# Top-k threshold steps, sample counts and turned index keys moved between the engines of a decoder trunk

### Which function is being tuned?

```python
def dsa_select_attend(q, qi, wi, k, v, ki, q_pos, k_pos, topk, rel_bias):
    T = q.shape[0]
    causal = k_pos[None, :] <= q_pos[:, None]
    idx = jnp.einsum('thd,sd->ths', qi.astype(F32), ki.astype(F32))
    score = jnp.einsum('th,ths->ts', wi.astype(F32), jax.nn.relu(idx))
    score = jnp.where(causal, score, -jnp.inf)
    _, sel = lax.top_k(score, topk)
    ks = jnp.take(k, sel, axis=0).astype(F32)
    vs = jnp.take(v, sel, axis=0).astype(F32)
...
    p = jax.nn.softmax(logits, axis=-1)
    o = jnp.einsum('tgrk,tkgd->tgrd', p, vs)
```

### Which lines change?

Both threshold steps of VectorE's blocks run on GpSimd. The sample's count is taken over the first 1056 columns by ScalarE and over the other 1056 by VectorE, and GpSimd joins the two counts with one more step. The turned sample index keys go through the l ring and are copied out by ScalarE, at the front of the next slot. The sample's index scores take one matmul for each key tile, with the high and low parts of the query side by side, where they took two that accumulated; VectorE adds the parts with a reduction and frees the x ring behind it. The ring of normalised outputs has three buffers, where it had two.

```diff
--- before.py
+++ after.py
@@ -614,6 +614,7 @@
 KV_AT = SMASK_AT + 3
 KV_STEP = 7
 NKEY_S = SEQ + NS
+NKEY_A = NKEY_S // 2
 
 
 def gslot(n, it):
@@ -626,7 +627,8 @@
 
 
 def l_front(gs):
-    out = [("s1", j) for j in range(3) if gs == TURN_AT + j // 2]
+    out = [("i1", b) for b in seq_at(gs, IDX_AT + 1)]
+    out += [("s1", j) for j in range(3) if gs == TURN_AT + j // 2]
     out += [("mt",)] if gs == SMASK_AT + 1 else []
     out += [("k1a", b) for b in seq_at(gs, KV_AT, KV_STEP)]
     return out + [("k2", b) for b in seq_at(gs, KV_AT + 2, KV_STEP)]
@@ -637,7 +639,7 @@
 
 
 def x_end(gs):
-    return [("i1", b) for b in seq_at(gs, IDX_AT + 1)] + [("k1b", b) for b in seq_at(gs, KV_AT, KV_STEP)]
+    return [("k1b", b) for b in seq_at(gs, KV_AT, KV_STEP)]
 
 
 def l_slot(n, it):
@@ -728,7 +730,7 @@
         pe.wait_ge(*E.on(b, g))
         pb = k.ps[2 * (LPOS[u] % 2)].bitcast(BF16)
         for r in range(4):
-            last = pe.transpose(pb[:, r * 128:(r + 1) * 128], k.onat[BGPOS[b, g] % 2][:, r, :], k.identb[:])
+            last = pe.transpose(pb[:, r * 128:(r + 1) * 128], k.onat[BGPOS[b, g] % 3][:, r, :], k.identb[:])
         last.then_inc(*E.l_ps.up(*u))
 
     def values(u):
@@ -777,7 +779,7 @@
             pe.wait_ge(*E.s_nv(0))
             last = pe.transpose(k.ps[bank][0:NS, 0:NS], k.ISn[:].rearrange("p b t -> p (b t)"), k.identf[0:NS, 0:NS])
         else:
-            pe.wait_ge(*E.x_dv("i2", NSEQ - 1))
+            pe.wait_ge(*E.s_is(NSEQ - 1))
             for i in range(8):
                 last = pe.transpose(k.ps[bank + i // 4][0:NS, (i % 4) * 128:(i % 4 + 1) * 128], k.ISa[:, 8 * j + i, :, :].rearrange("p b t -> p (b t)"), k.identf)
         last.then_inc(*E.l_ps.up("s1", j))
@@ -788,21 +790,18 @@
             pe.transpose(k.ps[bank].bitcast(BF16)[:, c * NS:(c + 1) * NS], k.maskS[:, c * 128:(c + 1) * 128], k.identb[0:NS, 0:NS])
         pe.transpose(k.ps[bank + 1].bitcast(BF16)[0:NS, 0:NS], k.maskS[:, SEQ:T], k.identb[0:NS, 0:NS]).then_inc(*E.l_ps.up("mt"))
 
-    def index_turn(b):
-        x_free(("i1", b))
+    def index_turn(b, bank):
         pe.wait_ge(*E.s_lo(b))
         for c in range(16):
-            last = pe.transpose(k.ps[6 + c // 8].bitcast(BF16)[:, (c % 8) * 128:(c % 8 + 1) * 128], k.IB2[b % 2][:, c, :], k.identb[:])
-        last.then_inc(*E.x_ps.up("i1", b))
+            last = pe.transpose(k.ps[bank + c // 8].bitcast(BF16)[:, (c % 8) * 128:(c % 8 + 1) * 128], k.IB2[b % 2][:, c, :], k.identb[:])
+        last.then_inc(*E.l_ps.up("i1", b))
 
     def index_score(b):
         x_free(("i2", b))
-        pe.wait_ge(*E.x_dv("i1", b))
+        pe.wait_ge(*E.l_ev("i1", b))
         for c in range(17):
-            n = 128 if c < 16 else NS
             lh = k.ITK[b % 2][:, c, :] if c < 16 else k.NTK[:]
-            for part in range(2):
-                last = pe.matmul(k.ps[6][0:n, c * 16:c * 16 + 16], lhsT=lh, rhs=k.QS[:, part, :, 4 * b:4 * b + 4], start=(part == 0), stop=(part == 1))
+            last = pe.matmul(k.ps[6 + c // 16][:, c % 16 * 32:c % 16 * 32 + 32], lhsT=lh, rhs=k.QS[:, :, :, 4 * b:4 * b + 4], start=True, stop=True)
         last.then_inc(*E.x_ps.up("i2", b))
 
     def s_values(b):
@@ -827,6 +826,8 @@
             pe.wait_ge(*E.l_ev(*LSEQ[p - 2]))
         if u[0] == "a":
             logits(u)
+        elif u[0] == "i1":
+            index_turn(u[1], bank)
         elif u[0] == "k1a":
             k_turn(u[1], 0, bank).then_inc(*E.l_ps.up(*u))
         elif u[0] == "k2":
@@ -870,11 +871,8 @@
         for kind, u in slot_work(n, it):
             score(u) if kind == "s" else step(u)
         for u in x_end(gs):
-            if u[0] == "i1":
-                index_turn(u[1])
-            else:
-                x_free(u)
-                k_turn(u[1], 8, 6).then_inc(*E.x_ps.up(*u))
+            x_free(u)
+            k_turn(u[1], 8, 6).then_inc(*E.x_ps.up(*u))
     for b in PAIRS[NPH - 1]:
         mask_t(b)
     for u in attend_units(NPH - 1):
@@ -911,6 +909,11 @@
             nj = len(chunks(u))
             act.activation(out=k.pT[i % 3][:, 0:nj, :].rearrange("p j t -> p (j t)"), in_=k.psall[:, bank * 512:(bank + nj) * 512],
                            func=AF.Exp).then_inc(*E.l_ev.up(*u))
+        elif u[0] == "i1":
+            b = u[1]
+            if b >= 2:
+                act.wait_ge(*E.x_ps("i2", b - 2))
+            act.copy(out=k.ITK[b % 2][:].rearrange("p c t -> p (c t)"), in_=k.psall[:, bank * 512:(bank + 2) * 512].bitcast(BF16)).then_inc(*E.l_ev.up(*u))
         elif u[0] == "k1a":
             b = u[1]
             if b:
@@ -948,12 +951,12 @@
 
     def s_count(it):
         act.wait_ge(*(E.s_mid(it - 1) if it else E.s_mid0(0)))
-        act.activation(out=k.maskS[:], in_=k.accS[:], func=AF.Sign, bias=k.sb_mid[:], scale=-1.0, accum_out=k.sb_cnt[:]).then_inc(*E.s_cnt.up(it))
+        act.activation(out=k.maskS[:, 0:NKEY_A], in_=k.accS[:, 0:NKEY_A], func=AF.Sign, bias=k.sb_mid[:], scale=-1.0, accum_out=k.sb_cnt[:]).then_inc(*E.s_cnt.up(it))
 
     def index_high(b):
         act.wait_ge(*E.s_ig[b % 2](b))
         if b >= 2:
-            act.wait_ge(*E.x_ps("i1", b - 2))
+            act.wait_ge(*E.l_ps("i1", b - 2))
         act.copy(out=k.IB2[b % 2][:, :, 0:64], in_=k.IG[b % 2][:]).then_inc(*E.s_hi.up(b))
 
     for n in range(2):
@@ -990,16 +993,16 @@
         g.wait_ge(*ch.now())
         g.tensor_scalar(out=k.b_mid[:, s:s + 1], in0=k.b_wh[:, s, 0:1], scalar1=k.b_lo[:, s:s + 1], scalar2=None, op0=ALU.add).then_inc(*E.r_mid.up(b))
 
-    def bisect(n, it):
-        b = PAIRS[n][0]
+    def bisect(n, it, i):
+        b = PAIRS[n][i]
         s, N = slot_of(b), 128 * (b + 1)
-        g.wait_ge(*E.c_cnt[0](n, it))
-        g.tensor_scalar(out=k.b_st[:, s:s + 1], in0=k.b_cnt[:, s:s + 1], scalar1=N - 510.5, scalar2=k.b_wh[:, s, it:it + 1],
-                        op0=ALU.is_le, op1=ALU.mult).then_inc(*ch.up())
+        g.wait_ge(*E.c_cnt[i](n, it))
+        g.tensor_scalar(out=k.b_st[:, s:s + 1], in0=k.b_cnt[:, s:s + 1], scalar1=N - 510.5 if i == 0 else 255.5, scalar2=k.b_wh[:, s, it:it + 1],
+                        op0=ALU.is_le if i == 0 else ALU.is_ge, op1=ALU.mult).then_inc(*ch.up())
         g.wait_ge(*ch.now())
         back = it + 1 if it + 1 < NBIS else it
         g.tensor_scalar(out=k.b_mid[:, s:s + 1], in0=k.b_st[:, s:s + 1], scalar1=k.b_mid[:, s:s + 1], scalar2=k.b_wh[:, s, back:back + 1],
-                        op0=ALU.add, op1=ALU.subtract).then_inc(*E.c_mid[0].up(n, it))
+                        op0=ALU.add, op1=ALU.subtract).then_inc(*E.c_mid[i].up(n, it))
 
     def s_range_small():
         g.wait_ge(*E.s_rg(0))
@@ -1011,7 +1014,10 @@
 
     def s_bisect(it):
         g.wait_ge(*E.s_cnt(it))
-        g.tensor_scalar(out=k.sb_st[:], in0=k.sb_cnt[:], scalar1=NKEY_S - 510.5, scalar2=k.sb_wh[:, it:it + 1],
+        g.wait_ge(*E.s_cnd(it))
+        g.tensor_scalar(out=k.sb_cnd[:], in0=k.sb_cnd[:], scalar1=-2.0, scalar2=k.sb_cnt[:], op0=ALU.mult, op1=ALU.add).then_inc(*ch.up())
+        g.wait_ge(*ch.now())
+        g.tensor_scalar(out=k.sb_st[:], in0=k.sb_cnd[:], scalar1=NKEY_A - 510.5, scalar2=k.sb_wh[:, it:it + 1],
                         op0=ALU.is_le, op1=ALU.mult).then_inc(*ch.up())
         g.wait_ge(*ch.now())
         back = it + 1 if it + 1 < NBIS else it
@@ -1042,7 +1048,8 @@
         range_small(b)
     for n, it in SLOTS:
         gs = gslot(n, it)
-        bisect(n, it)
+        bisect(n, it, 0)
+        bisect(n, it, 1)
         if gs == SBIS_AT - 1:
             s_range_small()
         if 0 <= gs - SBIS_AT < NBIS:
@@ -1051,7 +1058,7 @@
             if b + 2 < NSEQ:
                 gather_index(b + 2)
         if gs == TURN_AT:
-            g.wait_ge(*E.x_dv("i2", NSEQ - 1))
+            g.wait_ge(*E.x_ps("i2", NSEQ - 1))
             gather_k(0)
             gather_k(1)
             gather_v(0)
@@ -1116,18 +1123,10 @@
         v.tensor_scalar(out=k.junk[1][:, 0:N], in0=k.acc[s][:, 0:N], scalar1=k.b_mid[:, s:s + 1], scalar2=0.0,
                         op0=ALU.is_ge, op1=ALU.add, accum_out=k.b_cnt[:, s:s + 1]).then_inc(*E.c_cnt[1].up(n, it))
 
-    def flag(n, it):
-        s = slot_of(PAIRS[n][1])
-        v.wait_ge(*E.c_cnt[1](n, it))
-        v.tensor_scalar(out=k.b_st[:, s:s + 1], in0=k.b_cnt[:, s:s + 1], scalar1=255.5, scalar2=k.b_wh[:, s, it:it + 1],
-                        op0=ALU.is_ge, op1=ALU.mult).then_inc(*E.c_flag.up(n, it))
-
-    def move(n, it):
-        s = slot_of(PAIRS[n][1])
-        v.wait_ge(*E.c_flag(n, it))
-        back = it + 1 if it + 1 < NBIS else it
-        v.tensor_scalar(out=k.b_mid[:, s:s + 1], in0=k.b_st[:, s:s + 1], scalar1=k.b_mid[:, s:s + 1], scalar2=k.b_wh[:, s, back:back + 1],
-                        op0=ALU.add, op1=ALU.subtract).then_inc(*E.c_mid[1].up(n, it))
+    def s_count(it):
+        v.wait_ge(*(E.s_mid(it - 1) if it else E.s_mid0(0)))
+        v.tensor_scalar(out=k.maskS[:, NKEY_A:NKEY_S], in0=k.accS[:, NKEY_A:NKEY_S], scalar1=k.sb_mid[:], scalar2=0.0,
```

(54 more changed lines are left out.)

### Where does the old version spend its time?

One profiled execution on the slowest core, in us unless ns is written; L12 is line 12 of the kernel. 1 busy time (PEld: TensorE's weight loads), 2 busy tenths in 40 slices (PEclk: granted clock), 3 DMA queues, 4 the chain that ended last, 5 costly groups with the idle time before them and its releaser, 6 DMA issues.

```text
span 2903.8 us, 49872 instructions; the slowest of 8 cores (2884.8 to 2903.8 us)
## 1 busy us (share of the span) xinstructions
PE 2359.0 (81%) x15908; PEld 1212.4 (42%) x16140; DVE 1750.6 (60%) x3134; ACT 1208.9 (42%) x1840; POOL 596.1 (21%) x1020
## 2 busy tenths in 40 slices
PE   5883534566687779999999789787888888999999
PEld 3442422344455544444444334333443334444444
DVE  2556666786766645545656566566565664556557
ACT  2553349778687742421112434233343344411120
POOL 2652222322223320000000123122222230000000
PEclk9995555678798989999999899999999998999999
DMA  6212220242243535131132034536336345211203
GB/s 134 80 40 73 61 57 1 44 74 52 52 74 61 102 115 100 21 54 30 30 53 56 26 99 131 131 102 160 102 105 153 100 126 98 38 30 30 35 10 120
DMA packets 114906, 214.79 MB, mean 74 GB/s; under 512 B 8832, under 2 KB 47232, under 8 KB 114656
## 3 DMA queue, kind: packets, MB, share of 16 engines
q0 software_dynamic: 57536, 98.36, 20.1%
q1 hardware_dynamic: 57120, 113.23, 12.3%
HBM read 252.37 MB, written 49.17 MB: 104 GB/s over the span
## 4 chain that ended last, share of the span: by engine, by line
PE 59%; DVE 15%; issue 11%; ACT 7%; POOL 3%; DMA 3%; another core or an unknown queue 1%; DVEq 1%; POOLq 0%; ACTq 0%; SPq 0%
PE psall L1397 16%; PE psall L1424 15%; PE psall L1729 4%; PE psall L1715 3%; PE psall L1818 3%; PE psall L1310 2%; ACT junk L946 2%; PE psall L743 2%; DVE QK L1967 2%; DVE t L1964 2%; DVE junk L1116 1%; PE psall L720 1%; PE psall L387 1%; DVE t L1965 1%; DMA stb<-st_in 1%
## 5 line engine op out<-in xcount | busy, mean ns | idle before, releaser
L1424 PE MATMUL psall<-W,U 128*128 128x512 bf16 (+1 forms) x2133 | 473.3, 379 | 2.3
L1397 PE MATMUL psall<-HQ,W 128*128 128x512 bf16 (+1 forms) x2506 | 458.6, 342 | 3.8 <-issue 1.1
L1506 DVE SCALAR_TENSOR_TENSOR x<-psall,nrs,x 128x512 f32<-128x512 f32 (+1 forms) x544 | 404.9, 750 | 58.4 <-PE psall L1424 4.3
L1450 ACT ACTIVATE R<-psall 128x512 bf16<-128x512 f32 (+1 forms) x320 | 160.8, 521 | 620.3 <-PE psall L1397 619.0
L1485 DVE TENSOR_TENSOR U<-R 128x512 bf16<-128x512 bf16 (+1 forms) x320 | 116.3, 377 | 344.9 <-ACT R L1450 341.0
L1397 PEld LDWEIGHTS psall<-HQ,W 128*128 128x128 bf16 x2560 | 216.8, 98 | 248.5 <-issue 9.1
L1424 PEld LDWEIGHTS psall<-W,U 128*128 128x128 bf16 (+1 forms) x2176 | 211.5, 99 | 252.3 <-issue 7.2
L1116 DVE TENSOR_SCALAR_CACHE_REDUCE junk<-acc,b_mid 128x640 bf16<-128x640 f32 (+6 forms) x168 | 236.8, 1409 | 21.5 <-POOL b_mid L991 8.1
L946 ACT ACTIVATE junk<-acc,b_mid 128x768 bf16<-128x768 f32 (+6 forms) x168 | 229.5, 1366 | 34.1 <-POOL b_mid L1001 24.7
L743 PE MATMUL psall<-Vall,pT 128*128 128x128 bf16 x1088 | 121.9, 229 | 75.5 <-ACT pT L912 59.1
L912 ACT ACTIVATE pT<-psall 128x1024 bf16<-128x1024 f32 (+1 forms) x144 | 140.0, 976 | 71.7 <-PE psall L721 37.9
(11 more groups left out here) (277 smaller groups left out, 3923.7 us busy)
## 6 DMA issues: line engine op xcount, KB each, us to landing
stb<-st_in SPq DMA_DIRECT2D x64, 512.0 KB, 4.7
r_s<-stb SPq DMA_DIRECT2D x64, 512.0 KB, 3.4
W<-w_mlp_in POOLq DMA_DIRECT2D x16, 1024.0 KB, 14.4
W<-w_mlp_out POOLq DMA_DIRECT2D x16, 1024.0 KB, 9.9
xs<-x_p SPq DMA_DIRECT2D x16, 512.0 KB, 4.1
x<-x_p SPq DMA_DIRECT2D x16, 512.0 KB, 8.8
RT<-rot SPq DMA_DIRECT2D x16, 512.0 KB, 5.9
y_p<-x SPq DMA_DIRECT2D x16, 512.0 KB, 2.6
```

The source lines that it names most:

```text
L1397: last = pe.matmul(k.ps[u % 4][:, 0:n], lhsT=k.W1[w1_slot(l, fg)][:, kc, ffc * 128:(ffc + 1) * 128], rhs=k.HQ[:, kc, t0:t0 + n], start=(kc ...
L1424: last = pe.matmul(k.ps[4 + u % 4][0:n, :], lhsT=k.U[fg % 2][:, j, cols(c)], rhs=k.W2[fg % 3][:, j, half * 512:(half + 1) * 512], start=(j ...
L1450: act.activation(out=k.R[u % 2][:, 0:n], in_=k.ps[u % 4][:, 0:n], func=AF.Relu).then_inc(*E.u_r.up(l, fg, ffc, ti))
L1506: v.scalar_tensor_tensor(out=half_of(k, c, half), in0=k.ps[4 + u % 4][0:n, :], scalar=k.nrs[0:n, c:c + 1], in1=half_of(k, c, half), op0=AL ...
```

### How fast was the old version?

| | us |
|---|---|
| median of 3 runs | 2964.7 (2909.22 to 3133.63) |
| the profiled execution's own time | 2904.87 |
| span of the profiled core | 2903.8 |
| PE (TensorE) busy | 2359.0 (81%) |
| DVE (VectorE) busy | 1750.6 (60%) |
| ACT (ScalarE) busy | 1208.9 (42%) |
| POOL (GpSimd) busy | 596.1 (21%) |
| prompt counts on VectorE (L1116), 168 | 236.8 |
| prompt counts on ScalarE (L946), 168 | 229.5 |
| first half of GpSimd's threshold step (L997), 168 | 55.5 |

### Faster or slower?

Run time stayed within half a per cent, down by 0.3%.

Over 20 runs of each, the changed kernel took 2906.5 us and the kernel before 2914.1 us. The ratio is 0.997, with a 95% interval of 0.9956 to 0.9984: a gain of 0.3%, clear of noise, where 1.7% (50 us) was forecast. The measured time lies outside the range given. In some executions the four cores of one die ran at a lower granted clock and the launch took longer (3120.78 us with 0.82 on one die and 0.90 on the other, against 2904.53 us with 0.90 on both), and all ratios here leave these executions out.

A forecast was written before the change was run, and what follows sets the result against it. It took a serial PSUM-ring chain to bound the index slots and ScalarE the sample counting, with later work spread over three engines. Gains of 36 + 10 + 4 = 50 us off 2904.9 gave 2855 us, range 2825 to 2888.

The forecast's parts named there:

- a serial chain through one PSUM ring: Index slots: turn, VectorE's copy, scores, VectorE's sums, prompt score and relu set the pace, 7.7 us from turn to turn.
- the new round at 5.8 us: Index slots: 17 slots of 7.7 to 8.1 us fall to 5.8 us each, a gain of 32 to 39 us.
- the term for the gather: Index slots: the next limit is the gather, issued by GpSimd behind two threshold steps and landing 4.5 us after issue.
- The prediction's sum of both parts: Sample counting: ScalarE saves about 0.9 us a slot, VectorE gains some 1.4 and loses 0.48; about 10 us over 24 slots.
- 0 to 8 us of gain: Attention stage from 520 to 1050 us: VectorE loses 0.48 us of work a slot, but work is spread over three engines.
- its way to the other side: Late slots: VectorE's count waits for GpSimd's in-order steps, 0.5 us over 120 slots; without index gain, 2965 us.
- the sum: Whole kernel: 36 (index slots) + 10 (sample counting) + 4 (rest) = 50 us off the profiled 2904.9 us.
- The dense stages behind: After the attention stage: the dense stages don't change.

### Why was the prediction wrong?

The main cause: moving the threshold steps of VectorE's blocks onto GpSimd costs time, and this took back most of what the rest of the change gives. With those steps alone put back on VectorE the kernel took 2877.4 us (0.9882 of before), against 0.997 for the whole change; with those steps alone moved, in the kernel before, it took 2934.9 us, 1.0081 of before.

**The index slots.** (A round is the time from one copy of turned index keys to the next.) The prediction read a serial chain through one PSUM ring, 7.7 us a round, saw the turn and the copy leave it, and put the new round at 5.8 us. It came down only from 8.10 to 7.00. The reading of the ring was right: with it relieved and VectorE's own steps kept, the round is 5.77 us. What failed is the term for the gather. The prediction named it as the next limit, issued behind two threshold steps and landing 4.5 us later, and then gave it no time in the 5.8 us. In the changed kernel GpSimd issued it only when the counts of both engines were in and both thresholds moved, and ScalarE, in order, waited at the cast of the landed keys for 36.8 us (3.3 us before the change) with its copies, relus and counts behind it. With the gather issued ahead of the threshold steps, nothing else changed, that wait was 2.6 us, the round 5.74 us and the kernel took 2887.5 us. Fifteen rounds at 1.2 us are 18 us of the forecast gain.

**The sample counts.** Ten us were forecast from halving ScalarE's 2.09 us count and taking VectorE's two steps off it, and ten came: 105.5 to 95.5 us over 23 rounds. The larger part came from the steps: with VectorE's own steps the same rounds took 101.8 us, so the halved count by itself gave 3.7. It fits that VectorE is the fuller engine in that stretch (86.6 us of 100, and 91.3 of 100 with its own steps). The prediction's sum of both parts was right.

**The late stretch** (from the last sample count to the last mask). The prediction gave 0 to 8 us of gain, since VectorE is rid of 0.48 us a slot. The stretch grew by 19.7 us, from 523.7 to 543.4. VectorE's busy time was not what set the pace there: it had waited for TensorE by the hundred us before. What matters is when its next count can start, and this now waits for ScalarE's count and for two threshold steps one after the other, 105 us of new waits. The prediction had just this as its way to the other side, at 0.5 us over 120 slots, or 60 us (its 2965 us also leaves out the 10 us of the counting), but in the sum it was outweighed by VectorE's lighter load, and the stretch stood there as a gain of 4; it measured a loss of 20. With the steps alone moved, in the kernel before, the stretch was 543.6 us, so these steps are enough for the whole loss. With the waits of that order added to VectorE's own steps, and none of the instructions, the stretch grew from 529.0 to 535.6 us; with GpSimd's instructions it is 543.4. So about half is the lock step between the two counts (three fifths on cores 0 to 3, two fifths on cores 4 to 7), and the rest comes with the two further instructions of GpSimd (0.85 us from the start of the first to the end of the second, against 0.48 of busy time on VectorE) and what queues behind them. That remainder was not split further. The two kernels of this split ran on different chips, which makes it rough.

**Between the index slots and the counts.** The sum had no term for it. It grew from 22.1 to 27.3 us, with VectorE's own steps it is 21.1, and with those plus the two waits alone 26.6: the waits make nearly all of it. GpSimd issues six gathers there in the same order as the threshold steps, and they hold its queue from 381.6 to 388.9 us on core 4; that this is what VectorE waits for was not tested.

**What is left open.** Even with VectorE's own steps the gain is 1.2%, short of the 1.7% forecast: the counting rounds gave 3.7 us there in place of 10, and the late stretch took 529.0 us against 523.7 before, where 4 us of gain were in the sum. These 5.3 us are 8.3 on cores 0 to 3 and 2.4 on cores 4 to 7, and no run tells what they come from. The dense stages behind behave as forecast: from 1400 to 2000 us the granted clock is 0.97 on all eight cores in both kernels.

### What carries over to other kernels?

A small step that is moved to an idle engine is paid for in that engine's order, not in its busy time: everything that must be in before its place in the queue becomes a wait for the engine that gave it away, and everything behind it is issued later. Before such a move, list what stands ahead of the step and what stands behind it, above all DMA issues with a fixed landing time; here the index gather moved ahead of the two threshold steps was worth 18.5 us of the stage (778.1 to 759.6). A risk that is priced but left out of the sum should carry its share in the forecast.

### What did the runs show of the hardware?

GpSimd's short instructions can be held for the length of a VectorE instruction. In the changed kernel (core 4) the second half of a threshold step, which takes 0.38 us, took 1.51, and a gather issue that takes 1.03 us took 1.99, each while VectorE worked on two SBUF tensors, in L1194 a subtraction:

```profile
316.69 0.48 DVE L1100 SCALAR_TENSOR_TENSOR acc<-rt,wi,acc 128x256 f32<-128x256 f32 x1
317.09 1.22 DVE L1194 TENSOR_TENSOR IB<-IG,IB 128x1024 bf16<-128x1024 f32 x1
...
331.59 1.22 DVE L1194 TENSOR_TENSOR IB<-IG,IB 128x1024 bf16<-128x1024 f32 x1
```

```profile
316.96 1.51 POOL L1004 TENSOR_SCALAR b_mid<-b_st,b_mid,b_wh 128x1 f32<-128x1 f32 x1 [0.17 <-POOL b_st L1000]
...
331.73 1.99 POOL L1028 DMA_INDIRECT IG<-cache_i,IDX  x1 [0.20 <-issue]
```

These are not single cases. In the index slots of the eight cores 33 of the 240 second halves took 1.51 to 1.86 us, each of them across such a subtraction, and the rest at most 0.78. Of the 128 issues of the index gather, 13 began during a subtraction: they took 1.67 to 2.08 us and ended 0.9 us after it, and the other 115 took at most 1.12. So a step that stands ahead of a gather issue can cost it far more than the step's own 0.38 us.

The Trainium skill, in "SBUF — State Buffer", section "Who interferes with whom", says that a VectorE instruction with two SBUF inputs contends with a GpSimd instruction that reads SBUF, and that the shared port pair is an exclusive lock. The threshold steps agree: the one above began while L1100, also with two SBUF inputs (rt and acc), was running, and ended at 318.47, right after the subtraction (318.31). The same section infers that such a subtraction does not hold up descriptor generation. The 13 gather issues were held by one all the same; they read their list of rows (IDX) from SBUF, and whether it was this read or the descriptors that waited is not shown.

Also unexpected was the size of the effect of order: swapping two pairs of instructions in GpSimd's queue made the late stretch 33 us longer.
